# Sixteen of 48 modulation blocks moved out of the first feed-forward, into the delta rule and the second mixing

### What does this kernel compute?

```python
def modulation(cond, w_mod, b_mod):                 # w_mod: 1024 x 6144
    m = jax.nn.silu(cond) @ w_mod + b_mod
    return jnp.split(m[..., None, :], N_MOD, axis=-1)

x = first_block(x, ...)      # attention and convolution, mixing, then a feed-forward
sh1, sc1, gt1, sh2, sc2, gt2 = modulation(c, w_mod, b_mod)
csh1, csc1, cgt1, csh2, csc2, cgt2 = modulation(c_ctx, w_mod, b_mod)
hx = rms_norm_2(x, g_pre_mix) * (1 + sc1) + sh1
hc = rms_norm_2(ctx, g_pre_mix) * (1 + csc1) + csh1
s_f, s_b = context_states(hc, ...)
yx, _, _ = token_mixers(hx, ...)                    # projections, delta rule, pooling, w_out
x = x + gt1 * rms_norm_2(yx, g_post_mix)
hx = rms_norm_2(x, g_pre_ffn) * (1 + sc2) + sh2
x = x + gt2 * rms_norm_2(conv_glu_ffn(hx, w_up, conv_ffn, w_down), g_post_ffn)
```

### What does the change do?

Where 16 blocks stand.

Blocks 32 to 39 are computed in the delta rule, in one run behind the step that plans the first substitution. Blocks 40 to 47 are computed in the second mixing, two at a time, in turn with the steps of the first rows and ahead of the row that needs them. The weight plan moves with them, and the gain for the second feed-forward is worked out at the end of the delta rule.

```diff
@@ delta_rule
             for _ in range(n):
                 next(work)
+        while self.mods < 5 * KD:
+            self.modulate()
         self.streams = [[turning], [making], [solving]] + ...
         self.finish_background()
+        self.ffn_gain_ready = self.modulated_gain(self.ffn_gain, self.v_g_pre_ffn_2, 4, 1)
@@ second_mix_outputs
         def modulated_rows():
             yield from self.modulated_row(gain, spread, a["g_post_mix_2"], 2, free, gain_ready)
+            while self.mods < 6 * KD:
+                self.modulate()
+                if self.mods % 2:
+                    yield
             yield from self.modulated_row(self.post, spread, a["g_post_ffn_2"], 5, ...)
@@ first_plan
-    mods = [("mod", ...) for j in range(6 * KD)]
+    mods = mod_blocks(a)[:4 * KD]
@@ second_plan
     plan += row_blocks(a["t_z"], "z", 0, KD)
+    plan += mod_blocks(a)[4 * KD:]
     for _ in range(2):
         for c in range(2):
             plan += row_blocks(a["t_out"], "w_out", c * HALF, KD)
@@ schedule, then()
-        p.ffn_gain_ready = p.modulated_gain(p.ffn_gain, p.v_g_pre_ffn_2, 4, 1)
```

More of the change, by code:

```diff
@@ L2898, in first_plan @@
     plan += column_blocks(a["t_glu"], name, [(GA0, GC0)[slot] - GLU0 + j * P])
-    mods = [("mod", a["t_mod"][j].rearrange("p (k n) -> p k n", k=KD), KD, P, False) for j in range(6 * KD)]
+    mods = mod_blocks(a)[:4 * KD]
     for _ in range(2):
@@ L2907, in first_plan, with mod_blocks @@
     return plan + ffn_plan(a["t_ffn_in"], a["t_ffn_out"], ("ffn_gate", "ffn_up", "ffn_down"), mods)
+def mod_blocks(a):
+    return [("mod", a["t_mod"][j].rearrange("p (k n) -> p k n", k=KD), KD, P, False) for j in range(6 * KD)]
 def second_plan(a):
```

### What does the profiler show before the change?

The page is one execution under the profiler, slowest core; times in us unless marked ns, Lnnn a source line. Parts: engine busy times, 40 slices in busy tenths (PEclk is TensorE's granted clock), DMA queues, the critical chain, the costliest instruction groups (busy, mean ns, idle before and its releaser), DMA issues.

```text
span 4227.7 us, 44103 instructions
## 1 busy us (share of the span) xinstructions
PE 3712.0 (88%) x17841; PEld 3041.7 (72%) x17841; DVE 2006.7 (47%) x3446; ACT 1223.1 (29%) x1866; POOL 299.7 (7%) x374
## 2 busy tenths in 40 slices
PE   6799998898758999999999688758886789999998
PEld 5677877777546788888877576557775668877876
DVE  5654343434564542233333566456666444445542
ACT  3143233233233232232232333212221222223321
POOL 1000000100000000000000000033440000000000
PEclk9899898899879999999999799879997889999999
DMA  3511111111233543343333221221112322234222
GB/s 110 92 53 63 45 48 46 52 61 44 97 125 133 184 146 128 125 139 120 130 104 100 105 72 56 85 74 35 33 38 87 118 92 83 90 110 126 93 95 75
DMA packets 147918, 382.03 MB, mean 90 GB/s; under 512 B 46734, under 2 KB 49539, under 8 KB 147716
## 3 DMA queue, kind: packets, MB, share of 16 engines
q1 hardware_dynamic: 125204, 305.07, 21.8%
q0 software_dynamic: 22512, 74.14, 6.0%
HBM read 325.07 MB, written 54.07 MB: 90 GB/s over the span
## 4 chain that ended last, share of the span: by engine, by line
PE 53%; DVE 11%; DMA 4%; ACT 3%; issue 2%; POOL 1%; POOLq 0%; SPq 0%; DVEq 0%; ACTq 0%
PE bank L1898 33%; PE bank L1979 12%; PE bank L1903 4%; DMA scratch_x<-x 1%; DVE acc L2594 1%; PE bank L1909 1%; DVE prod L2705 1%; DVE wlo L2346 1%; DMA x<-scratch_x 1%; ACT whi L2115 1%; DMA conv<-scratch_conv 1%; DVE X L2708 0%; PE bank L1995 0%; PE bank L1994 0%; PE bank L1993 0%
## 5 line engine op out<-in xcount | busy, mean ns | idle before, releaser
L2346 DVE TENSOR_TENSOR wlo<-raw,whi 128x1024 fp32r<-128x1024 f32 (+1 forms) x421 | 503.9, 1202 | 940.0 <-ACT whi L2115 937.9
L1898 PE MATMUL bank<-half_hi,whi 128*128 128x512 f32 x1672 | 668.3, 400 | 11.6 <-DVE x L2518 7.2
L1898 PE MATMUL bank<-half_hi,wlo 128*128 128x512 f32 x1672 | 664.6, 398 | 0.0
L1898 PE MATMUL bank<-half_lo,whi 128*128 128x512 f32 x1672 | 663.6, 397 | 0.0
L2115 ACT ACTIVATE whi<-raw 128x1024 fp32r<-128x1024 f32 (+1 forms) x421 | 433.4, 1035 | 574.0 <-PE bank L1979 272.5
L1898 PE MATMUL bank<-h_hi,whi 128*128 128x512 f32 x1032 | 421.0, 408 | 3.0 <-DVE h_lo L2472 1.6
L1898 PE MATMUL bank<-h_hi,wlo 128*128 128x512 f32 x1032 | 412.7, 400 | 0.0
L1898 PE MATMUL bank<-h_lo,whi 128*128 128x512 f32 x1032 | 412.1, 399 | 0.0
L1898 PEld LDWEIGHTS bank<-half_hi,whi 128*128 128x128 f32 x1672 | 316.7, 189 | 86.1 <-issue 9.6
L1898 PEld LDWEIGHTS bank<-half_lo,whi 128*128 128x128 f32 x1672 | 316.8, 189 | 74.8 <-issue 0.5
L1898 PEld LDWEIGHTS bank<-half_hi,wlo 128*128 128x128 f32 x1672 | 315.9, 189 | 72.7
(11 more groups left out here) (378 smaller groups left out, 5421.5 us busy)
## 6 DMA issues: line engine op xcount, KB each, us to landing
raw<-in_t_ffn_in_dram SPq DMA_DIRECT2D x88, 512.0 KB, 4.5
raw<-in_t_up_dram SPq DMA_DIRECT2D x88, 512.0 KB, 3.5
raw<-in_t_mod_dram SPq DMA_DIRECT2D x48, 512.0 KB, 3.6
raw<-in_t_ffn_out_dram SPq DMA_DIRECT2D x44, 512.0 KB, 3.6
raw<-in_t_down_dram SPq DMA_DIRECT2D x44, 512.0 KB, 3.5
raw<-in_t_glu_dram SPq DMA_DIRECT2D x32, 512.0 KB, 3.6
raw<-in_t_qk_dram SPq DMA_DIRECT2D x24, 512.0 KB, 3.5
scratch_x<-x POOLq DMA_DIRECT2D x24, 512.0 KB, 4.5
```

What stands on the lines that cost most here:

```text
L1898: done = pe.matmul(out, lhsT, rhs, start=n == 0, stop=n == len(terms) - 1)
L2346: dve.tensor_tensor(st.lo, st.raw, st.hi.bitcast(F32), ALU.subtract).then_inc(sems["weight_dve"], 1)
```

### What were the times without the change?

| what | before |
|---|---|
| median of three runs | 4231.28 us |
| profiled execution, its own time | 4229.51 us |
| its span | 4227.7 us |
| TensorE busy | 3712.0 us (88%) |
| VectorE busy | 2006.7 us (47%) |
| ScalarE busy | 1223.1 us (29%) |
| granted TensorE clock over the span | 0.927 |
| granted clock, first feed-forward (1518 to 1804 and 1931 to 2196 us) | 1.00 |
| granted clock, 2700 to 2830 us (start of the delta rule) | 0.79 |
| granted clock, 3205 to 3272 us (start of the second mixing) | 0.69 |
| weight load of a modulation product, least / median / most | 187 / 192 / 335 ns |

### What did the forecast say?

The prediction took the kernel as bound by TensorE where blocks leave and by an order of waits where they arrive. Its terms, -28.7 - 2 + 12 + 16 = -2.7 us, gave 4228 us, between 4211 and 4246.

### Did it help?

New time over old: 1.0067, so slower.

| | before | after |
|---|---|---|
| median of four runs | 4231.36 us (4222.26 to 4236.55) | 4262.03 us (4254.57 to 4267.9) |
| ratio, 95% interval | | 1.0067 (1.0055 to 1.008) |
| profiled execution, own time / span | 4229.51 / 4227.7 us | 4254.57 / 4252.8 us |
| TensorE busy | 3712.0 us | 3736.1 us |
| VectorE busy | 2006.7 us | 2009.3 us |

A forecast was written before the change was run, and what follows sets the result against it.

The forecast's parts named there:

- a gain of 28.7 us: First feed-forward: a block costs TensorE 1.79 us, so 16 blocks fewer save 28.7 us.
- 2 us beside it: Before the delta rule's phase: the four splits of output weights that ran last there go too, saving an estimated 2 us.
- costs of 12 and 16 us: Behind the first substitution, queued fetches delay q and k: 12 us; in the second mixing, output projection starts 16 us later.
- two rounds of loads of 3.6 us: Behind the first substitution: two load rounds, each followed by products and next fetch, put the q and k load about 2790.
- the strongest way to the other side: Queue waits cost 20 us in either place, every block at the lower clock: 4241 us; slower by over 0.3%: 0.23.

### Why was the prediction wrong?

The forecast was 4228 us, no measurable change, from a gain of 28.7 us, 2 us beside it, and costs of 12 and 16 us. Measured were 4262 us against 4231 us. The main cause is that the two costs together are about twice the gain: in the traces the delta rule's start takes 16.3 us more and the second mixing 24.7 us more, 41 us in all, while the first feed-forward gives 18.75 us. In both places five blocks ran in a row at a granted clock of 0.50, 3.4 us each, and fetches in the SyncE queue waited for the buffers that they held. Against the forecast the gain was 10 us short, the mixing 8.7 us and the delta rule 4.3 us dearer, and the 2 us were not there. With eight blocks moved, into the delta rule alone, the kernel took 6 to 7 us more than before, with eight moved into the mixing alone 13 us more, and with 16 blocks computed nowhere 13 us less.

1. *A block out of the feed-forward saves 1.79 us, 16 save 28.7 us.* Wrong in size: 18.75 us. It holds for the first eight (14.2 us in the kernels where only eight were moved), not for the next. The price was the mean of blocks that stood between wide products (512 moving columns) in a gapless run. The last of them also filled TensorE's time while the last hidden column and the bank of the next half became ready, and their unsplit fetches kept splits out of VectorE's way. Without them there are 2.27 us and 3.46 us of idle, and the products behind each ran at a lower clock for a while (0.91 in the mean of the 20 us around the first, 0.89 in the 30 us around the second, 1.00 in both before).

2. *Splits no longer run ahead of the delta rule: 2 us.* Not seen; the stretch from the feed-forward's second half to the delta rule took 2.2 us more in the changed kernel and 2.3 us more with the blocks left out.

3. *Behind the substitution the fetches wait for buffers, and the load of q and k stands behind them: 12 us.* The mechanism was right, the size wrong: the load was issued 17.9 us later, and 16.3 us were left at the second substitution. The forecast put the load about 13 us later, by two rounds of loads of 3.6 us and the products between them, which leaves some 6 us for products. In the trace one load of 3.92 us lay on the chain and behind it four blocks' products, 13.83 us or 3.46 us each, at a granted clock of 0.50. With one product a block in place of eight the load came only 9.3 us later; with one load for all eight blocks it came in time, but TensorE was busy with them for 24.39 us and the start still took 8.7 us more. So products and fetches each cost by themselves (the start took 12.7 us more in the first of these two runs), and in the changed kernel each waits for the other. If the eight blocks had run at 1.79 us each, 14.3 us, they would have fitted the idle time of 14.77 us, had they all been loaded; that is an estimate.

4. *In the mixing the row loads of the third and fourth tile come late behind fetches that wait for products, the first output block is fetched and split behind them, and the output projection starts 16 us later.* Right in kind, wrong in place and size. The third and fourth tile ran as before. The fifth began 25.4 us late. Its row load was issued 34.4 us later than before, behind the fetches of five blocks and five blocks of output weights; and in VectorE's order it stood behind five blocks' products in a row (17.07 us at a granted clock of 0.50), the load of the gain row, which waits for the last of them, and the splits of the output weights. VectorE bounds this stage with 7.35 us a tile, so what stands in its order counts in full. The projection's start, the event that had been forecast, was 22.3 us later within the stage. With one of the eight products of each moved block 17.5 us of the cost were left; with one load for all eight blocks 26.6 us, but there the next output weights still waited for the buffer of that one block. So the products in a row and the fetches in the queue both hold the stage up; how they share the 24.7 us stays open.

5. *If every block ran at the lower clock and the queue cost 20 us in either place, 4241 us.* This was named as the strongest way to the other side and was what happened in kind: the two costs came to 41 us, where it has 40 us. With the gain 12 us smaller (18.75 us in place of 28.7 + 2) that makes about 4254 us. The rest up to 4262 us, 8 us, lies outside what the three stages show and isn't explained; 2.8 us of it are in other stretches of the profiled execution, and that was the fastest of its four. The mean clock of 0.79 and 0.69 in the two places stood in the profile before; it was named for the mixing, but the forecast for the delta rule doesn't mention it.

### What carries over to other kernels?

Work that is moved into an engine's idle time has to be priced at that place: at the clock that the engine has there, with only those operands that are loaded already, and with every queue and engine that will stand behind it in program order. A filler between wide products is worth less than its mean time when it is taken out of the last places, since there it fills a wait. A stage whose engines are mostly idle isn't a free stage if one in-order engine, here VectorE, walks through it without slack, or if its loads stand in one queue behind fetches that wait for a buffer.

### What did the runs show of the hardware?

Eight products of a block with two moving columns each, which the trace records as 16, take 1.76 us among wide products at a granted clock of 1.00, and 3.41 us at 0.50. In a row they didn't bring the clock up: 80 records back to back, 17.07 us, stayed at 0.50. They didn't hold it either. With one load for all eight blocks their products stood behind the substitution in one run, in which TensorE was busy without a gap; the clock was 0.89 in the mean of the first 4 us and 0.50 in the 20 us behind them, 0.57 over the whole. The windows of that kernel:

```profile
2753.00:2777.00 24.00, 24.00 (x129) 24.00 (x129) 5.26 (x19) 0.72 (x2) 4.14 (x4) 0.57 0.37 110
...
2753.00:2757.00 4.00, 4.00 (x35) 4.00 (x34) 3.66 (x11) 0.72 (x2) 0.00 (x0) 0.89 0.00 0
2757.00:2777.00 20.00, 20.00 (x96) 20.00 (x96) 1.60 (x9) 0.00 (x0) 4.14 (x4) 0.50 0.45 132
```

Wide products of the output projection (512 moving columns) did bring it up. In the trace before they started at the lower clock three times, with 0.76 to 0.78 us for the first and mostly 0.63 us for those behind it; the sixth, the twelfth and the eighth were the first to take 0.39 or 0.40 us. The Trainium skill, on the page "TensorE: Matmul & The Clock Gate", Part 1, says that activity of the array releases its clock from 1.2 to 2.4 GHz. For the wide products the traces agree. For these narrow ones they don't: the engine is shown as busy for 16.88 of 17.00 us, all of it at 0.50, and the measurement decides.
